# Sparse attention of the new tokens: the distance bias from three bfloat16 parts of its table in one pass

### Which function is being tuned?

```python
def attend_selected(q, k_sel, v_sel, q_pos, key_idx, valid, tab):
    s = jnp.einsum('nqhd,nqkhd->nhqk', q, k_sel).astype(F32) * HEAD_DIM ** -0.5
    bias = jnp.take(tab, rel_bucket(q_pos[None, :, None] - key_idx), axis=0)
    s = s + bias.transpose(0, 3, 1, 2).astype(F32)
    s = jnp.where(valid[:, None], s, -jnp.inf)
    p = jax.nn.softmax(s, axis=-1)
    return jnp.einsum('nhqk,nqkhd->nqhd', p, v_sel.astype(F32))
```

### What does the change do?

The table is split into three bfloat16 parts, each the rest that the part before it left, and the three stand one under another as 96 rows of `tabr`, with the "masked" row as the 97th. The one-hot matrix has the same 32 rows three times and the 97th, as 16-bit words of a bfloat16 one; past and new keys are now in one matrix of 1056 columns. One bfloat16 product with 97 rows takes the place of one fp32 product with 33. The masks of keys not chosen become bfloat16 too. The one-hot matrix is loaded last of the constants, in four loads, one for each token. DVE makes the tables behind `keep_keys(5)` instead of at its start.

```diff
+    keys = [one_hot(rel_bucket(np.concatenate([PAST + l - key, np.tile(l - np.arange(L_NEW), N_SEQ)]))) for l in range(L_NEW)]
+    hot = np.stack(keys, 1)
+    c["dsa_hot"] = (np.concatenate([hot[0:BUCKETS]] * 3 + [hot[BUCKETS:NB]]) * BF16_ONE).astype(np.uint16)
...
-        tabr = sb("tabr_dsa", [NB, L_NEW, P])
-        hot, hot_new = sb("hot_s", [NB, L_NEW, PAST]), sb("hot_new_s", [NB, L_NEW, TS])
+        tabr, hot16 = sb16("tabr_dsa", [B3 + 1, L_NEW, P]), sb16("hot_s", [B3 + 1, L_NEW, S_KEYS + TS - L_NEW], U16)
+        hot = hot16[:, :, :].bitcast(BF16)
+        tab, rest, part = sb("tab_thrice", [B3, DSA_H]), sb("tab_rest", [B3, 2, DSA_H]), sb16("tab_parts", [B3 + 1, 3, DSA_H])
+        left_out, chosen = sb16("left_out_s", [TS, PAST]), sb16("dsa_rows_b", [TS, 2, P])
...
-            act.dma_start(hot[:, :, :], S.c["dsa_hot"]).then_inc(hot_in, 16)
-            act.dma_start(hot_new[:, :, :], S.c["dsa_hot_new"]).then_inc(hot_in, 16)
+            for i in range(3):
+                act.dma_start(tab[i * BUCKETS:(i + 1) * BUCKETS, :], S.d["rel_bias"][:, 12:12 + DSA_H]).then_inc(tab_in, 16)
             act.dma_start(sel[:, :, :], S.c["dsa_rows"]).then_inc(consts, 16)
             act.dma_start(other[:, :, :], S.c["dsa_other"]).then_inc(consts, 16)
             act.dma_start(own_head[:, :], S.c["dsa_row_head"]).then_inc(consts, 16)
+            for l in range(L_NEW):
+                act.dma_start(hot16[:, l, :], S.c["dsa_hot"][:, l, :]).then_inc(hot_in, 16)
...
+            def tables():
+                done = chain(dve, tab_step)
+                dve.wait_ge(tab_in, 48)
+                done(dve.tensor_copy(part[0:B3, 0, :], tab[:, :]))
+                done(dve.tensor_tensor(rest[:, 0, :], tab[:, :], part[0:B3, 0, :], ALU.subtract))
+                done(dve.tensor_copy(part[0:B3, 1, :], rest[:, 0, :]))
+                done(dve.tensor_tensor(rest[:, 1, :], rest[:, 0, :], part[0:B3, 1, :], ALU.subtract))
+                dve.memset(part[B3:B3 + 1, 2, :], MASKED)
+                done(dve.tensor_copy(part[0:B3, 2, :], rest[:, 1, :]))
+                for i in range(3):
+                    rows = slice(i * BUCKETS, (i + 1) * BUCKETS + (1 if i == 2 else 0))
+                    for l in range(L_NEW):
+                        dve.tensor_copy(tabr[rows, l, :].rearrange("b (n h l) -> b n h l", n=4, h=DSA_H)[:, :, :, l],
+                                        part[rows, i, :].unsqueeze(1).broadcast_to([BUCKETS + (1 if i == 2 else 0), 4, DSA_H]))
+                dve.wait_ge(consts, 48)
+                dve.tensor_copy(chosen[:, :, :], sel[:, :, :])
+                dve.tensor_copy(left_out[:, :], work_s[:, 0:PAST])
...
             for q in range(KQ):
                 keep_keys(q)
+                if q == 5:
+                    tables()
...
-                        of = hot[:, l, at:at + n] if at < PAST else hot_new[:, l, :]
-                        pe.matmul(s_ps[half][:, at:at + n], tabr[:, l, :], of, start=False, stop=False)
-                    last = pe.matmul(s_ps[half][:, at:at + n], sel[:, half, :], work_s[:, at:at + n] if at < PAST else new_mask[:, :], start=False, stop=True)
+                        pe.matmul(s_ps[half][:, at:at + n], tabr[:, l, :], hot[:, l, at:at + n], start=False, stop=False)
+                    last = pe.matmul(s_ps[half][:, at:at + n], chosen[:, half, :], left_out[:, at:at + n] if at < PAST else new_mask[:, :], start=False, stop=True)
...
-                    pe.wait_ge(hot_in, 32)
+                    pe.wait_ge(hot_in, 16 * L_NEW)
```

More of the change, by code:

```diff
@@ L23 @@
 U8 = mybir.dt.uint8
+U16 = mybir.dt.uint16
 ALU = mybir.AluOpType
@@ L57 @@
 MASKED = -1e30
+BF16_ONE = 0x3F80
 LARGE = 3e38
@@ L121, in shape_constants @@
     key = np.arange(PAST)
-    c["dsa_hot"] = np.stack([one_hot(rel_bucket(PAST + l - key)) for l in range(L_NEW)], 1)
-    c["dsa_hot_new"] = np.stack([one_hot(rel_bucket(np.tile(l - np.arange(L_NEW), N_SEQ))) for l in range(L_NEW)], 1)
+    keys = [one_hot(rel_bucket(np.concatenate([PAST + l - key, np.tile(l - np.arange(L_NEW), N_SEQ)]))) for l in range(L_NEW)]
+    hot = np.stack(keys, 1)
+    c["dsa_hot"] = (np.concatenate([hot[0:BUCKETS]] * 3 + [hot[BUCKETS:NB]]) * BF16_ONE).astype(np.uint16)
     row_n = np.arange(P) // (L_NEW * HPG)
@@ L3301, in dsa_sample @@
 def dsa_sample(nc, S, big, work, work_s, dv_new, cached):
+    B3 = 3 * BUCKETS
     probs = [work[:, half * S_COLS:(half + 1) * S_COLS] for half in range(2)]
@@ L3310, in dsa_sample @@
         qb = sb("qb_dsa", [P, 4, N_SEQ, 32])
-        tabr = sb("tabr_dsa", [NB, L_NEW, P])
-        hot, hot_new = sb("hot_s", [NB, L_NEW, PAST]), sb("hot_new_s", [NB, L_NEW, TS])
+        sb16 = lambda n, s, dt=BF16: ctx.enter_context(nc.sbuf_tensor(n, s, dt))
+        tabr, hot16 = sb16("tabr_dsa", [B3 + 1, L_NEW, P]), sb16("hot_s", [B3 + 1, L_NEW, S_KEYS + TS - L_NEW], U16)
+        hot = hot16[:, :, :].bitcast(BF16)
+        tab, rest, part = sb("tab_thrice", [B3, DSA_H]), sb("tab_rest", [B3, 2, DSA_H]), sb16("tab_parts", [B3 + 1, 3, DSA_H])
+        left_out, chosen = sb16("left_out_s", [TS, PAST]), sb16("dsa_rows_b", [TS, 2, P])
         sel, other = sb("dsa_rows", [TS, 2, P]), sb("dsa_other", [P, 2, TS])
-        new_mask = sb("new_taken", [TS, TS])
+        new_mask = sb16("new_taken", [TS, TS])
         own_head = sb("own_head", [P, DSA_H])
@@ L3320, in dsa_sample @@
         stat = sb("stat_s", [P, 2, 3])
-        consts, zeroed, queries_made, tables_made, hot_in, scored, complete, maxima, exps = add_sems(
-            nc, *("ds_" + x for x in ("consts", "zeroed", "queries_made", "tables_made", "hot_in", "scored", "complete", "maxima", "exps")))
+        consts, zeroed, queries_made, tables_made, hot_in, tab_in, tab_step, scored, complete, maxima, exps = add_sems(
+            nc, *("ds_" + x for x in ("consts", "zeroed", "queries_made", "tables_made", "hot_in", "tab_in", "tab_step", "scored", "complete", "maxima", "exps")))
         copied_even, copied_odd, probs_turned, probs_kept, summed, inverted, own_made, halves_made, out_turned = add_sems(
@@ L3412, in _ @@
             last.then_inc(queries_made, 1)
[L3413 to L3417, removed]
+            def tables():
[15 more added lines that the diff above has]
+                dve.tensor_copy(left_out[:, :], work_s[:, 0:PAST])
+                dve.tensor_copy(new_mask[:, :].rearrange("t (n l) -> t n l", n=N_SEQ),
+                                work_s[:, PAST:S_KEYS].unsqueeze(1).broadcast_to([TS, N_SEQ, L_NEW])).then_inc(tables_made, 1)
             for q in range(KQ):
                 keep_keys(q)
+                if q == 5:
+                    tables()
                 if q == N_PAGES:
                     maximum(0)
-            dve.wait_ge(consts, 48)
             keep_probs(0)
```

### What did one profiled run look like?

How to read it: one execution, slowest core, us unless ns; L and a number is a source line. 1 busy time by engine, 2 the same in 40 slices (tenths; PEclk the granted TensorE clock), 3 DMA queues, 4 the chain that set the end, 5 groups by cost and what they waited for, 6 DMA issues and landing times. The chain is left out here.

```text
span 3253.0 us, 47731 instructions
## 1 busy us (share of the span) xinstructions
PE 3026.7 (93%) x19734; PEld 2790.8 (86%) x19749; DVE 1537.2 (47%) x2251; ACT 922.0 (28%) x1464; POOL 153.0 (5%) x106
## 2 busy tenths in 40 slices
PE   8999789799999999997699989799889999999999
PEld 7998776599999999996489888355489999999998
DVE  4299444643322322342697888553243332332333
ACT  3155254442211111122322432463133311111110
POOL 0022100000000000000011021001100000000000
PEclk9999898899999999998798999898799999999999
DMA  5438155211111111112112010504431111111111
GB/s 159 123 124 285 49 148 186 90 56 45 45 45 45 44 47 45 44 47 80 36 48 54 14 30 25 183 14 164 169 112 46 45 46 45 45 41 49 45 41 70
DMA packets 277414, 246.50 MB, mean 76 GB/s; under 512 B 29112, under 2 KB 252281, under 8 KB 275201
## 3 DMA queue, kind: packets, MB, share of 16 engines
q1 hardware_dynamic: 263388, 198.94, 20.2%
q10 hardware_dynamic: 9894, 32.66, 2.9%
q0 software_dynamic: 4000, 13.11, 1.1%
HBM read 216.09 MB, written 62.44 MB: 86 GB/s over the span
## 5 line engine op out<-in xcount | busy, mean ns | idle before, releaser
L236 PE MATMUL ps<-h_given,w_parts_given 128*128 128x352 f32 x6048 | 979.8, 323 | 0.0
L236 PEld LDWEIGHTS ps<-h_given,w_parts_given 128*128 128x128 f32 x6048 | 979.0, 188 | 0.0
L236 PE MATMUL ps<-hidden_ffn,w_parts_given 128*128 128x352 f32 x4176 | 683.7, 326 | 22.0 <-DVE w_parts_given L212 22.0
L236 PEld LDWEIGHTS ps<-hidden_ffn,w_parts_given 128*128 128x128 f32 x4176 | 681.8, 190 | 23.1 <-issue 23.0
L212 DVE TENSOR_TENSOR w_parts_given<-w_given,w_parts_given 128x1024 fp32r<-128x1024 f32 (+2 forms) x154 | 181.8, 1181 | 626.4 <-ACT w_parts_given L208 626.4
L208 ACT ACTIVATE w_parts_given<-w_given 128x1024 fp32r<-128x1024 f32 (+2 forms) x154 | 157.9, 1026 | 915.0 <-PE ps L236 870.4
L1841 DVE TENSOR_TENSOR home<-home,ps 128x1056 f32<-128x1056 f32 (+1 forms) x64 | 80.2, 1254 | 431.1 <-PE ps L236 407.2
L2525 PE MATMUL ps<-h_given,w_parts_cd 128*128 128x352 f32 x1152 | 194.9, 331 | 9.8 <-ACT w_parts_cd L2494 9.8
L2525 PEld LDWEIGHTS ps<-h_given,w_parts_cd 128*128 128x128 f32 x1152 | 190.6, 194 | 12.5 <-ACT w_parts_cd L2494 6.9
L733 DVE SCALAR_TENSOR_TENSOR yT<-uT,taps,yT 128x1024 f32<-128x1024 f32 x120 | 152.9, 1274 | 0.0
L236 PE MATMUL ps<-h,w_parts_ab 128*128 128x352 f32 x720 | 121.8, 330 | 14.5 <-DVE h L583 10.1
(11 more groups left out here) (428 smaller groups left out, 3300.0 us busy)
## 6 DMA issues: line engine op xcount, KB each, us to landing
w_given<-in_w_ffn_gate SPq DMA_DIRECT2D x44, 512.0 KB, 3.8
w_given<-in_w_ffn_up SPq DMA_DIRECT2D x44, 512.0 KB, 3.8
kv_early<-in_cache_dsa_kv SPq DMA_DIRECT2D x60, 256.0 KB, 3.4
w_given<-in_w_ffn_down SPq DMA_DIRECT2D x32, 448.0 KB, 3.8
w_ab<-in_w_in_ab SPq DMA_DIRECT2D x26, 512.0 KB, 4.3
w_cd<-in_w_in_cd SPq DMA_DIRECT2D x24, 512.0 KB, 4.1
x_spill<-home SPq DMA_DIRECT2D x2, 4224.0 KB, 13.4
home<-x_spill SPq DMA_DIRECT2D x2, 4224.0 KB
```

The source lines that it names most:

```text
L236: last = pe.matmul(S.ps[:, j * 1536 + at:j * 1536 + at + size], w[:, k, j, :], x[:, k, t:t + size], start=k == 0 and n == 0, stop=k == kt ...
```

### What were the times without the change?

| | us |
|---|---|
| median of 3 runs | 3252.52 |
| lowest and highest | 3249.26 and 3256.09 |
| the profiled execution | 3254.61 |
| its span, first to last instruction | 3253.0 |
| first load of the stage (ACT) to the last copy of its results | 2223.7 to 2357.2 |

### Faster or slower?

Change in run time: +0.16%.

The changed kernel takes 3259.82 us, the median of 20 runs (3252.57 to 3268.75), against 3252.53 us of the kernel before on the same chip (20 runs); the ratio is 1.0016, with a 95% interval of 1.0009 to 1.0023. That is 2.9 to 7.5 us slower, where 3257 (3248 to 3268) was forecast. So one bfloat16 pass in place of the fp32 products, worth 26 to 29 us on TensorE, made the kernel a little slower.

What follows compares the result with a forecast made beforehand. TensorE, busy almost the whole span, was taken as the bound. A bias start 34.9 us later, less 15.5 and 13.6 for the bias halves and 0.7 twice for clock, gave +4.4 on 3252.5: 3257 us, range 3248 to 3268.

Steps and rivals of the forecast that it cites:

- 97 rows on one engine: One-hot loads: 97 is prime, so all four share one DMA engine; the 388 rows cost 34 to 45 us.
- The queue holds ScalarE: One-hot issues: the queue accepts about 130 rows per engine, then blocks ScalarE; its first key copy moves by 32.2 us.
- The rest of the rows is there when the quads are done: Before half 0's bias: the other 130 rows move beside nine quads; start at 2294.5 instead of 2294.0, plus 34.9 altogether.
- The tables: VectorE behind quad 5: a 3.8 us block makes quad 6 late, plus 2.4; smaller memset minus 0.2; together plus 2.2 us.
- Bias 0: TensorE's bias of half 0: bf16 products shorten it from 19.1 to 3.6 us at full clock, minus 15.5.
- The first rival: One-hot loads: queue does not hold ScalarE; TensorE idles before the bias, which runs at half clock; +10.3, 3263 us; chance 0.28.
- my own case: The case worked out: one engine moves the one-hot rows and ScalarE is held; 3257 us, 3250 to 3262; chance 0.50.
- Bias 1: TensorE's bias of half 1: bf16 products shorten it from 17.2 to 3.6 us, minus 13.6.
- The clock afterwards: Stretches behind the two biases: TensorE's clock gains little, minus 0.7 us each; ends 0 and 4.0 or 5.6.
- The sum: Whole kernel: 34.9 - 15.5 - 0.7 - 13.6 - 0.7 = +4.4 us on 3252.5, giving 3257.
- The second: Rival on the one-hot loads: they spread over many engines and land within microseconds; -28.3, 3224 us; chance 0.12.
- The third: Rival on the one-hot loads: one engine exceeds 24.1 GB/s, 77 ns per row; -4.6, 3248 us; chance 0.10.

Runs made afterwards that it cites:

- 96 rows: Changed kernel with four one-hot loads of 96 rows each and the masked slot's row in a fifth load: 3228.70 us, ratio 0.9922.
- 98 rows: Changed kernel with a row of zeros added to table and one-hot matrix, so each load has 98 rows: 3228.40 us, ratio 0.9919.
- two loads: Changed kernel loading only the ones of tokens 0 and 1, reused for tokens 2 and 3, in two 97-row loads: 3240.70 us, ratio 0.9960.
- pieces with 97 rows: Changed kernel, its 97-row loads kept, with the table block cut into five pieces behind quads 2 to 6: 3256.55 us, ratio 1.0005.
- hold only: Kernel with 98 rows plus four unread 97-row loads issued by ScalarE, waited for only at the second half's probability transposes: 3248.95 us, ratio 0.9986.
- pieces with 98 rows: Kernel with 98 rows, with the table block cut into five pieces behind quads 2 to 6: 3224.19 us, ratio 0.9914.
- One load: Changed kernel with the ones in one load of 97 rows of 8448 bytes instead of four of 2112: 3252.81 us, ratio 0.9998.
- half load: Changed kernel loading only the ones of tokens 0 and 1, reused for 2 and 3, in one load of 97 4224-byte rows: 3233.09 us, ratio 0.9939.

### Why was the prediction right, and where it was off?

The sign and the mechanism came out. Three terms were mis-sized, the hold by -11, the rest of the rows by +7 and bias 0 by +2.6 us; that they cancel to within a microsecond, and so that the size came out this well, is luck.

- **97 rows on one engine.** Right. The share of 6.3% over a whole window, with never more than two rows in flight, is one engine; 96 and 98 rows end it. The rule of the Trainium skill ("DMA: Bandwidth & Descriptors", section "Why a DMA increments its semaphore by 16 and not by 1") held for 97, 98 and 96: one engine for the prime, many for the others. That these are 14 and 16, as its rule gives, no row shows; q10's 32.9% in four microseconds is at least five.
- **The queue holds ScalarE.** Right, and too long: plus 32.2 us forecast for the first key copy, plus 21.0 measured (25.62 - 4.63). Two figures in it were off. The limit of 130 rows, read from the earlier trace rows, is 176 to 222 here: 222 rows were unmoved when ScalarE was let go in the changed kernel, 176 with two loads. And a row alone took 85 ns, not the 106 I had put between 88 and 117; the earlier trace rows was the wrong row to lean on, the 25 GB/s are near the engine's sixteenth of the earlier trace rows.
- **The rest of the rows is there when the quads are done.** Wrong: TensorE waited 6.75 us for them, where I had 0.5. I let 130 rows move beside nine quads' pages; 222 were left, and beside pages each took 188 to 234 ns. From the end of the hold to bias 0 I had 34.0 us (2260.5 to 2294.5); it was 41.1 (2255.61 to 2296.73): the 31.4 of before (36.02 - 4.63), 2.0 for the tables, 1.0 more without them (the first quads, 2256.3 to 2262, ran at a granted clock of 0.50) and 6.75. So bias 0 came plus 30.7 us, forecast plus 34.9: a hold 11.2 us too long and a rest 7.1 too short.
- **The tables.** The block took 3.48 us (forecast 3.8), TensorE's stall was 1.89, and in all it delayed the quads by 2.0 us (forecast 2.2): from the first key copy to the wait at bias 0 it is 34.4 us with the block (66.74 - 25.62 - 6.75) and 32.3 with the pieces (67.16 - 25.87 - 8.95). It cost the changed kernel nothing, as the pieces with 97 rows showed: TensorE had to wait for the ones anyway. With 98 rows the block cost 3.3 us (39.27 - 4.57 against 31.4), for there the transposes behind the same stall ran slower, 1.12 us for four against the 0.66 shown above:

```profile
2258.68 1.12 PE L3465 MATMUL ps<-ident,kv_early 128*128 128x128 f32 x4 [1.90 <-DVE kT L3383]
```

- **Bias 0.** Forecast 3.6 us, minus 15.5; it took 6.20, minus 12.9. The first rival had that figure and the reason: a TensorE that has stood begins at 1.2 GHz. I had no stand in my own case, so no slow clock. Without a stand it is 3.63 or 3.64 us (96 rows, 98 rows, hold only, pieces with 98 rows).
- **Bias 1.** 3.61 us, minus 13.6, as forecast.
- **The clock afterwards.** Minus 0.5 from the maximum of half 0 to bias 1 (40.35 to 39.89 us) and minus 0.2 behind half 1 (20.90 to 20.68), forecast minus 0.7 each. The clock did not stay up behind bias 0: it was 0.50 from 2303 to 2310 us too.
- **The sum.** 30.7 - 12.9 - 0.5 - 13.6 - 0.2 = +3.5, the stage's own +3.5; forecast +4.4, measured 2.9 to 7.5.
- **The rivals.** One load comes nearest to the world of the first one, in which ScalarE is not held. It gave no change, where I had 3263: TensorE stood 23.5 us, not 35. But its rows are long; at the 253 ns that a short row took beside the pages, 388 of them would take 98 us, an estimate, so this rival as I meant it would have been dearer than I priced it. The second is the kernels with 96 and 98 rows: 3228, where I had 3224. The third had 77 ns for a row alone, and 85 were measured; ScalarE came free even earlier than it said (21.0 us late, not 23.7), but by the queue's larger limit, and its 3248 did not come.

Two points stay open. One is why the number of rows that a queue takes differs: 176 with two loads, and in the changed kernel 178 when its second load was taken, 203 at the third and 222 at the fourth (q10 had 372, 300 and 222 of the 388 rows to move then). The other is by what order the engine shares its time among the queues.

### What carries over to other kernels?

Before you load a tile by rows, look at the divisors of the row count: a 97th row can put a load of many engines on one, and a row of zeros more, or the odd row in a load of its own, was worth 31 us of the stage here. When a late load both holds the engine that issues it and is waited for, mend the cause: the two delays lie over each other, and removing either alone gave back 3 and 7 of the 31 us that removing both did (stage +3.5 to +0.2, to -3.6, to -27.1). Cut small work into the pauses of the engine that does it, but only where nothing later waits longer.

### What did the hardware show beyond that?

- A load on one engine pays for its neighbours by the row, and not by the byte alone. Beside the page loads a row of 2112 bytes took 253 ns, one of 4224 bytes 409 and one of 8448 bytes 621 (each from the first issue to bias 0, over the rows); alone, 2112 bytes took 85. That is 8, 10 and 14 GB/s against 25, so the same bytes in long rows came 9 us sooner (39.7 against 49.1 us). The rows themselves move as fast as alone: by q10's share a row of 2112 bytes takes 86 ns (2.3% of 16 engines for 15 us, over 64 rows) and one of 8448 bytes 360 (3.9%, 26 rows). The rest, 148 and 217 ns a row in those windows, is time in which the queue's rows stand.
- A held issue made the pages stop, and so gave the engine to the ones. This fits that four loads with a hold of 22.8 us and one load without any had their ones in within 64 and 60 us of the first issue.
- A stand of 2.98 us of TensorE, with a granted clock of 1.00 in it, was followed by 6.1 us at 0.51 (half load). In all five kernels in which TensorE stood right before bias 0, that took 6.1 to 6.2 us, in the four others with the bfloat16 product 3.6. So this wait of 2.98 us cost 2.5 more. Shorter stands can do it too, but need not: behind the 1.90 us at the tables the granted clock was 0.50 from 2258.7 to 2261.6 with 98 rows, behind the 1.89 us of the changed kernel it stayed at 1.00.
